# In an attention loop on ScalarE, the next block's exponentials are issued before the current block's scaling

## The chip, the cores and the metric

The kernel runs on one core of one Trainium2 chip. The metric is the device time of one execution of the whole program in microseconds (us): the median of three executions is 4126.3 us (4122.54 to 4128.8). All data is float32.

Engine names: PE is TensorE (matmuls and transposes; PEld its weight loads), DVE is VectorE, ACT is ScalarE, POOL is GpSimd, SP is SyncE, which here only issues DMAs. Each engine works through its own list of instructions in order, and the engines meet by semaphores: `wait_ge(s, v)` holds an engine until semaphore `s` has reached `v`, `then_inc(s, 1)` raises it when the instruction is done.

## The reference

The model is two transformer-like blocks one after the other on 512 tokens of width 1024. The first has gated mixing, dilated attention and a mixture of 32 experts; the second has a recurrent memory (mLSTM) beside a grouped-query attention, and then a layer that gathers rows of two large tables. The change lies in the attention of the second block. After normalising and rotating q and k, it is this:

```python
def _attn_latent(q, k_lat, v_lat, k_ctx, v_ctx):
    B_, G_, R_, L_, DH_ = q.shape                # 1, 2 kv groups, 4 heads each, 512 tokens, 64
    k = jnp.concatenate([k_lat, k_ctx], axis=2)  # 512 + 256 = 768 keys
    v = jnp.concatenate([v_lat, v_ctx], axis=2)
    ...
    def block(qi):
        s = jnp.einsum('bgrqd,bgkd->bgrqk', qi, k) * ATTN_SCALE
        p = jax.nn.softmax(s.astype(jnp.float32), axis=-1).astype(v.dtype)
        return jnp.einsum('bgrqk,bgkd->bgrqd', p, v)
```

So each of 8 heads x 512 queries sees all 768 keys. The softmax needs the maximum of a row, the exponentials with their sum, and a division by that sum.

## The kernel before

The program is a row of stages, each with its own semaphores, and `end_stage` puts a barrier of all engines between two of them: `first_mix`, `first_merge`, `experts`, `second_project`, `second_heads`, `route_peer`. `second_heads` first runs the recurrent memory in six steps and then the attention. Nothing of `route_peer`, not even its loads, starts before the barrier behind the attention.

The attention is cut into 16 pairs (`PAIRS2 = NT * REP`): pair n is one tile of 128 queries (t = n // 4) and one head of each of the two groups (r = n % 4), so 2 x 768 scores for each of 128 queries. For each pair these steps follow one another; the prediction uses the names in bold:

- **scores(n)**, PE, L1772 to L1784: 128 x 1536 scores into three banks of PSUM, `both(n)`. There are two such sets, for even and odd n. It waits until copy(n-2) has emptied the set (`s_aT`, L1776).
- **max(n)**, DVE, L1991 to L1997: the maximum of each row in each group (L1996) and times -1/8 (L1997), for the bias. It raises `s_am`.
- **exp(n)**, ACT, `exponentials`, L1843 to L1852: two activations of 128x768, from PSUM to `pr` in SBUF, with the row sums. It waits for `s_am` (max(n)).
- **den(n)**, DVE, L1999 to L2004: the reciprocals of the sums; raises `s_rd`.
- **scale(n)**, ACT, L1859 to L1863: waits for den(n); two activations of 128x768 in place in `pr`; raises `s_ap`.
- **turn(n)**, PE, L1786 to L1793: waits for scale(n); 12 transposes of 128x128 from `pr` into `both(n)`.
- **copy(n)**, DVE, L2015 to L2018: waits for turn(n); 128x1536 from PSUM to `pT` in SBUF, which empties `both(n)`.
- **attend(n)**, PE, L1795 to L1807: 24 matmuls of `pT` with the values.

The order on each engine is written out by hand. PE: scores(0), scores(1), and then in round n: turn(n), attend(n-1), scores(n+2). DVE: max(0), max(1), den(0), and in round n: copy(n), den(n+1), max(n+2); in rounds 4 to 11 six small operations for the output of the memory ("the memory's normalisation", L2029 to L2031), in rounds 5, 9 and 13 a copy of an output (L2009). ACT before: exp(0), and in round n: scale(n), exp(n+1); in round 2 a square root ahead (L1858), with a table load in front of it and one behind. `pr` has two buffers, by n % 2, so exp(n+1) writes another one than scale(n) works on.

Of the kernel before, what the change touches and what calls it, by code (L numbers as in the profile page):

```python
# [1597 lines left out]
def second_heads(nc, A, K, dram, ident, tri, mod, ps, S, mix):  # L1598
# [6 lines left out]
    with ExitStack() as ctx:  # L1605
# [41 lines left out]
        PAIRS2 = NT * REP  # L1647
# [16 lines left out]
        def both(n):  # L1664

            return ps[:, 3 * (n % 2):3 * (n % 2) + 3, :].rearrange("p a b -> p (a b)")
# [5 lines left out]
        with nc.Block() as block:  # L1672
            @block.sync
            def _(sp):
                sp.dma_start(negm[:, :, :], K["negm"]).then_inc(s_load, 16)
                sp.dma_start(bg[:, :], A["b_gates_2"].unsqueeze(0).broadcast_to([P, 16])).then_inc(s_load, 16)
                sp.dma_start(mh[:, :], A["mh_norm_w_2"].unsqueeze(0).broadcast_to([P, MH * MD])).then_inc(s_load, 16)
                sp.dma_start(rope[:, :, :, :, :], K["rope"]).then_inc(s_load, 16)
                sp.dma_start(qn[:, 0, :], A["q_norm_w_2"].unsqueeze(0).broadcast_to([P, DH])).then_inc(s_load, 16)
                sp.dma_start(qn[:, 1, :], A["k_norm_w_2"].unsqueeze(0).broadcast_to([P, DH])).then_inc(s_load, 16)  # L1680
# [138 lines left out]
            @block.scalar  # L1819
            def _(act):  # L1820
                act.wait_ge(s_abs, 1)
                act.activation(lf[:, :, :, :], lf[:, :, :, :], ACT.Exp, scale=-1.0).then_inc(s_lf1, 1)
                act.wait_ge(s_one, 1)
                act.activation(lf[:, :, :, :], lf[:, :, :, :], ACT.Ln).then_inc(s_lf2, 1)
                for i in range(len(steps)):
                    lat = i >= NTC
                    c = i - NTC
                    if i == 1:
                        act.wait_ge(s_rq, 1)
                        act.activation(rq[:, :, :], rq[:, :, :], ACT.Sqrt).then_inc(s_sd, 1)  # L1830
                    act.wait_ge(s_e, i + 1)
                    act.activation(e4, e4, ACT.Exp).then_inc(s_ex, 1)
                    if lat:
                        for u in range(8):
                            last = act.activation(lgd[:, u, :], lgd[:, u, :], ACT.Exp, bias=nbias[:, u:u + 1])
                        last.then_inc(s_d, 1)
                        act.wait_ge(s_st, c + 1)
                        act.copy(sT[:, :, :].rearrange("p (a b) s -> p a (b s)", a=2), ps[:, 0:2, :]).then_inc(s_sT, 1)
                act.wait_ge(s_tq, 1)
                act.copy(qT[:, :, :], ps[:, 0:4, :])  # L1840
                act.copy(kT[:, 0:T], ps[:, 4, :])
                act.copy(kT[:, T:], ps[:, 5, 0:TC]).then_inc(s_qT, 1)
                def exponentials(n):  # L1843

                    act.wait_ge(s_am, n + 1)
                    if n >= 2:
                        act.wait_ge(s_at, n - 1)
                        act.wait_ge(s_rd, n - 1)
                    for g in range(AKV):
                        last = act.activation(pr[:, n % 2, g, :], both(n)[:, g * TA:(g + 1) * TA], ACT.Exp, scale=DH ** -0.5,  # L1850
                                              bias=mxq[:, n % 2, g:g + 1], accum_out=dn[:, n % 2, g:g + 1])
                    last.then_inc(s_ae, 1)  # L1852

                exponentials(0)
                for n in range(PAIRS2):
                    if n == 2:
                        act.wait_ge(s_var, 1)
                        act.activation(rs[:, :], rs[:, :], ACT.Sqrt).then_inc(s_sd, 1)  # L1858
                    act.wait_ge(s_rd, n + 1)  # L1859
                    act.wait_ge(s_ae, n + 1)  # L1860
                    for g in range(AKV):
                        last = act.activation(pr[:, n % 2, g, :], pr[:, n % 2, g, :], ACT.Copy, scale=rd[:, n % 2, g:g + 1])
                    last.then_inc(s_ap, 1)  # L1863
                    if n + 1 < PAIRS2:
                        exponentials(n + 1)

            @block.vector
            def _(dve):
# [750 lines left out]
```

## Time and profile before

| | value |
|---|---|
| median of three executions | 4126.3 us (4122.54 to 4128.8) |
| the profiled execution | 4122.54 us, of it span 4120.8 us |
| busy over the span | PE 83%, DVE 48%, POOL 23%, ACT 16% |
| mean granted clock of PE | 0.922 of full |
| the stretch copy(0) to copy(14) in the attention | 112.22 us |

How to read the rows of the section below. A windows row has the stretch in us from the start of the span, its length, the busy time of PE, PEld, DVE, ACT and POOL with the number of instructions, the granted clock of PE (1 is full), the DMA share and GB/s. A grouped row has line, engine, operation, output<-inputs, shape, count, then busy us and mean ns of one, then the idle time of the engine just before them and what ended it. A timeline row has the start in us, the time of the row in us (several like instructions may be merged, with their count behind x), engine, line, operation, output<-inputs, and in brackets how long the engine was idle before it and what ended that. In them `ps` is PSUM, `ko` is `pr` (it lies in that tensor), `h_sq` is `pT`, `h_mxq` the maxima, `h_dn` and `h_rd` the sums and their reciprocals, `h_kT` and `h_qT` keys and queries. SPq is a DMA issued by SP.

### The profile page before, as it was taken

How to read it: one execution, taken by the hardware profiler on the slowest of the kernel's cores; microseconds unless marked ns; L12 is line 12 of the kernel's file. 1: busy time of each engine (PE TensorE's matmuls, PEld its weight loads, DVE VectorE, ACT ScalarE, POOL GpSimd, SP SyncE). 2: the span in 40 equal slices, each digit the busy share in tenths (PEclk: the TensorE clock that was granted, in tenths of full speed). 3: DMA queues.
4: the chain of work that ended last, by engine and by line, in shares of the span. 5: the costliest groups of instructions: out<-in, count | busy, mean ns of one | idle time of the engine just before them, and what ended most of it. 6: DMA issues, size and time to landing. Idle time of an engine off the chain costs nothing. (4 is left out here: it accounts for less than half of the span.)

```text
span 4120.8 us, 37527 instructions
## 1 busy us (share of the span) xinstructions
PE 3426.4 (83%) x11876; PEld 1539.3 (37%) x11877; DVE 1973.6 (48%) x4086; ACT 659.6 (16%) x1532; POOL 932.9 (23%) x811
## 2 busy tenths in 40 slices
PE   7988998587899979999869845778788788888876
PEld 3345443332233323333335434544333233333332
DVE  5834223422333232232244055656666767667676
ACT  1011121000000000000022111412222222222212
POOL 2000000102222221021220040003444444444443
PEclk9999999699999989999989966899999999999998
DMA  9825333469999995597972000038999999999997
GB/s 333 284 87 200 137 115 114 188 229 408 376 364 366 364 412 233 215 363 283 385 262 98 27 0 0 1 150 345 421 415 412 421 408 408 422 403 422 417 421 327
DMA packets 194149, 1157.36 MB, mean 281 GB/s; under 512 B 25659, under 2 KB 27995, under 8 KB 74356
## 3 DMA queue, kind: packets, MB, share of 16 engines
q1 hardware_dynamic: 97140, 565.17, 35.3%
q0 software_dynamic: 80576, 564.05, 33.5%
q10 hardware_dynamic: 16320, 26.75, 2.1%
q8 instruction: 57, 0.93, 0.1%
q14 instruction: 56, 0.46, 0.0%
HBM read 1128.96 MB, written 48.68 MB: 286 GB/s over the span
## 5 line engine op out<-in xcount | busy, mean ns | idle before, releaser
L2462 DVE SCALAR_TENSOR_TENSOR mod<-q_uv,mix 128x1024 f32<-128x1024 f32 x512 | 627.1, 1225 | 391.5 <-DMA q_uv<-in_peer_uv,q_picks 387.0
L1149 PE MATMUL ps<-wt,e_xT 128*64 128x512 f32 x3200 | 729.4, 609 | 97.7 <-DMA wt<-in_w_exp 96.9
L2167 POOL DMA_INDIRECT q_uv<-in_peer_uv,q_picks x512 | 569.5, 1112 | 1053.9 <-PE ps L2259 720.8
L2259 PE MATMUL ps<-q_uv,q_dg 128*128 128x512 f32 x1024 | 518.7, 663 | 144.5 <-ACT q_dg L2336 144.5
L2259 PE MATMUL ps<-q_uv,tri 128*128 128x512 f32 x1024 | 465.4, 608 | 81.3 <-ACT tri L2336 81.3
L1129 POOL COPY wt<-e_land 128x2048 f32<-128x2048 f32 x124 | 237.7, 1917 | 1019.4 <-DMA e_land<-in_w_exp 1019.4
L1149 PEld LDWEIGHTS ps<-wt,e_xT 128*64 128x64 f32 x3200 | 236.9, 140 | 580.5 <-issue 430.0
L2259 PEld LDWEIGHTS ps<-q_uv,q_dg 128*128 128x128 f32 x1024 | 213.1, 213 | 441.1 <-issue 441.1
L1149 PE MATMUL ps<-wt,e_aT 128*64 128x512 f32 x1600 | 356.0, 597 | 21.5 <-ACT e_aT L1202 21.5
L2259 PEld LDWEIGHTS ps<-q_uv,tri 128*128 128x128 f32 x1024 | 194.9, 194 | 348.0 <-issue 347.9
L454 PE MATMUL ps<-hT,wt 128*128 128x512 f32 x640 | 285.1, 602 | 1.5 <-DVE wt L781 1.5
L1284 DVE TENSOR_TENSOR e_yb<-ps,e_bias 128x512 f32<-128x512 f32 x50 | 34.6, 691 | 361.2 <-PE ps L1149 361.2
L1202 ACT COPY e_aT<-ps 128x512 f32<-128x512 f32 x50 | 29.3, 586 | 1109.4 <-PE ps L1137 1109.4
L1149 PEld LDWEIGHTS ps<-wt,e_aT 128*64 128x64 f32 x1600 | 114.5, 137 | 231.0 <-issue 231.0
L454 PEld LDWEIGHTS ps<-hT,wt 128*128 128x128 f32 x640 | 120.8, 192 | 151.0 <-issue 145.1
L2330 ACT ACTIVATE q_ap<-q_ap 128x4 f32<-128x4 f32 x128 | 26.3, 205 | 934.0 <-DVE mod L2462 934.0
L1270 DVE TENSOR_TENSOR e_ut<-ps,e_bias 128x512 f32<-128x512 f32 x50 | 34.6, 692 | 249.8 <-PE ps L1149 249.8
L666 DVE SCALAR_TENSOR_TENSOR x<-mod,small,x 128x512 f32<-128x512 f32 x168 | 129.2, 769 | 32.0 <-DMA mod<-in_w_ada_units 20.2
L1424 PE MATMUL ps<-p_ring,p_hT 128*128 128x512 f32 (+1 forms) x352 | 137.3, 553 | 7.0 <-DMA p_ring<-in_w_in 7.0
L454 PE MATMUL ps<-wt,hT 128*128 128x512 f32 x256 | 116.6, 612 | 0.7 <-ACT hT L556 0.7
L2216 PE MATMUL ps<-q_hT,q_wq 128*128 128x512 f32 x224 | 98.4, 592 | 0.0
L1424 PEld LDWEIGHTS ps<-p_ring,p_hT 128*128 128x128 f32 x352 | 68.3, 195 | 74.5 <-issue 66.3
(439 smaller groups left out, 3402.7 us busy)
## 6 DMA issues: line engine op xcount, KB each, us to landing
wt<-in_w_exp SPq DMA_DIRECT2D x260, 1024.0 KB, 17.5
e_land<-in_w_exp SPq DMA_DIRECT2D x124, 1024.0 KB, 24.4
wt<-in_w_in_units SPq DMA_DIRECT2D x15, 2048.0 KB, 11.1
mod<-in_w_mod_units SPq DMA_DIRECT2D x48, 512.0 KB, 5.8
scratch_xs<-const_zeros SPq DMA_DIRECT2D x8, 2080.0 KB, 9.4
mod<-in_w_ada_units SPq DMA_DIRECT2D x32, 512.0 KB, 7.5
p_ring<-in_w_in SPq DMA_DIRECT2D x7, 2048.0 KB, 10.6
e_xg<-scratch_xs ACTq DMA_DIRECT2D x104, 128.0 KB, 7.3
```

What stands on the lines that cost most here:

```text
L454: last = nc.tensor.matmul(ps[:, j, :], lhs, rhs, start=(k == 0), stop=(k == kt - 1))
L666: last = dve.scalar_tensor_tensor(at, quarter[:, q, kk, :], cs[:, v, k:k + 1], at, ALU.mult, ALU.add)
L1129: nc.gpsimd.tensor_copy(wt[:, 8 + u], land[:, u]).then_inc(s_cp[u], 1)
L1149: ins = nc.tensor.matmul(ps[64 * h:64 * h + 64, at, :], lhs[:, k % 4, 64 * (k // 4):64 * (k // 4) + 64], wt[:, u, a, h * W:(h + 1) * W], s ...
L1202: nc.scalar.copy(dst, ps[:, at, :].rearrange("p (k q) -> p k q", k=4)).then_inc(kept, 1)
L1270: link(dve.tensor_tensor(ut[:, :], ps[:, U, :], bias[:, 1, :], ALU.add))
L1284: dve.tensor_tensor(yb[:, :], ps[:, Y, :], bias[:, 2, :], ALU.add).then_inc(s_y, 1)
L1424: last = nc.tensor.matmul(ps[:, m % NBANK, 0:rhs.shape[1]], lhs, rhs, start=(k == 0), stop=(k == KD - 1))
L2167: pool.indirect_dma_start(out=uv[:, n % NR, :, :].rearrange("p a d -> p (a d)"), out_offset=None, in_=A["peer_uv"], in_offset=bass.Indirec ...
L2216: last = nc.tensor.matmul(ps[:, 6 + c, :], wq[:, h % 2, k, c * NK:(c + 1) * NK], hT[:, k, :], start=(k == 0), stop=(k == KD - 1))
L2259: last = nc.tensor.matmul(acc(t)[:, c, :], dg(n), uv[:, n % NR, 1, c * W:(c + 1) * W], start=fresh, stop=closing)
L2462: dve.scalar_tensor_tensor(junk[:, n % 2, :], uv[:, n % NR, 0, :], 1.0, mix[:, tile_of(k), :], ALU.mult, ALU.mult, accum_out=ap[:, k % 2, ...
```

## The change

In round n, ACT now issues exp(n+1) ahead of scale(n) and its two waits. Nothing else is touched. In the changed kernel the scaling's line is L1864.

```diff
@@ -1856,13 +1856,13 @@
                     if n == 2:
                         act.wait_ge(s_var, 1)
                         act.activation(rs[:, :], rs[:, :], ACT.Sqrt).then_inc(s_sd, 1)
+                    if n + 1 < PAIRS2:
+                        exponentials(n + 1)
                     act.wait_ge(s_rd, n + 1)
                     act.wait_ge(s_ae, n + 1)
                     for g in range(AKV):
                         last = act.activation(pr[:, n % 2, g, :], pr[:, n % 2, g, :], ACT.Copy, scale=rd[:, n % 2, g:g + 1])
                     last.then_inc(s_ap, 1)
-                    if n + 1 < PAIRS2:
-                        exponentials(n + 1)
```

ScalarE's list from the start of the attention, before (L1850 is one group of exp, x2 for a pair's two groups; L1862 scale; L1858 the square root in round 2):

```order
L1842 COPY h_kT<-ps 128x256
L1850 ACTIVATE ko,h_dn<-ps,h_mxq 128x768 x2
L1862 ACTIVATE ko<-ko,h_rd 128x768 x2
L1850 ACTIVATE ko,h_dn<-ps,h_mxq 128x768 x2
L1862 ACTIVATE ko<-ko,h_rd 128x768 x2
L1850 ACTIVATE ko,h_dn<-ps,h_mxq 128x768 x2
L1858 ACT_TABLE_LOAD
L1858 ACTIVATE h_rs<-h_rs 128x16
L1862 ACTIVATE ko<-ko,h_rd 128x768 x2
L1850 ACT_TABLE_LOAD
L1850 ACTIVATE ko,h_dn<-ps,h_mxq 128x768 x2
L1862 ACTIVATE ko<-ko,h_rd 128x768 x2
```

The same place on ScalarE in the changed kernel (L1864 is scale):

```order
L1842 COPY h_kT<-ps 128x256
L1850 ACTIVATE ko,h_dn<-ps,h_mxq 128x768 x4
L1864 ACTIVATE ko<-ko,h_rd 128x768 x2
L1850 ACTIVATE ko,h_dn<-ps,h_mxq 128x768 x2
L1864 ACTIVATE ko<-ko,h_rd 128x768 x2
L1858 ACT_TABLE_LOAD
L1858 ACTIVATE h_rs<-h_rs 128x16
L1850 ACT_TABLE_LOAD
L1850 ACTIVATE ko,h_dn<-ps,h_mxq 128x768 x2
L1864 ACTIVATE ko<-ko,h_rd 128x768 x2
```

exp(0) and exp(1) now stand together at the start, each later scale(n) stands behind exp(n+1), and the two table loads stand with only the square root between them. At the end scale(14) and scale(15) stand together. The lists of PE, DVE, POOL and SP are the same.

## Rows read from the trace of the kernel before

**Rows 1.** Windows view, from copy(0) to copy(14).

```profile
2567.26:2679.48 112.22, 86.87 (x612) 58.80 (x614) 68.63 (x109) 52.16 (x84) 0.00 (x0) 0.85 0.00 1
```

**Rows 2.** Groups by line and shape, attention only: exp, scale and copy.

```profile
L1850 ACT ACTIVATE ko<-ps,h_mxq 128x768 f32<-128x768 f32 x32 | 28.5, 896 | 46.4 <-DVE h_mxq L1997 46.4
L1862 ACT ACTIVATE ko<-ko,h_rd 128x768 f32<-128x768 f32 x32 | 28.1, 926 | 22.4 <-DVE h_rd L2004 22.4
L2018 DVE COPY h_sq<-ps 128x1536 f32<-128x1536 f32 x16 | 28.1, 1755 | 11.2 <-PE ps L1792 11.0
```

**Rows 3.** Timeline of one round, n = 6, from copy(6) to copy(7).

```profile
2613.20 1.75 DVE L2018 COPY h_sq<-ps 128x1536 f32<-128x1536 f32 x1
2615.01 2.31 PE L1781 MATMUL ps<-h_kT,h_qT 64*128 64x512 f32 x8 [2.17 <-DVE h_sq L2018]
2615.06 1.76 ACT L1862 ACTIVATE ko<-ko,h_rd 128x768 f32<-128x768 f32 x2 [2.52 <-DVE h_rd L2004]
2617.24 1.53 PE L1792 MATMUL ps<-ident,ko 128*128 128x128 f32 x12
2617.35 1.76 DVE L1996 TENSOR_REDUCE h_mxq<-ps 128x2 f32<-128x1536 f32 x1 [2.33 <-PE ps L1781]
2618.70 1.53 PE L1803 MATMUL ps<-h_sq,zr 128*64 128x128 f32 x24
2619.22 0.34 DVE L2029 TENSOR_SCALAR mix<-mix,h_mv,h_rs 128x128 f32<-128x128 f32 x1
2619.35 0.90 ACT L1850 ACTIVATE ko<-ps,h_mxq 128x768 f32<-128x768 f32 x1 [2.53 <-DVE h_mxq L1997]
...
2620.96 0.29 DVE L2031 TENSOR_TENSOR mix<-mix,ko 128x128 f32<-128x128 f32 x1
2621.02 0.20 ACT L1850 ACTIVATION_READ_ACCUMULATOR ko<-ps,h_mxq 128x1 f32 x1
2621.28 1.76 DVE L2018 COPY h_sq<-ps 128x1536 f32<-128x1536 f32 x1
```

**Rows 4.** Timeline of the opening, from max(1) to scores(2).

```profile
2560.52 1.76 DVE L1996 TENSOR_REDUCE h_mxq<-ps 128x2 f32<-128x1536 f32 x1 [0.77 <-PE ps L1781]
...
2562.58 1.76 ACT L1862 ACTIVATE ko<-ko,h_rd 128x768 f32<-128x768 f32 x2 [0.92 <-DVE h_rd L2004]
2564.25 0.88 ACT L1850 ACTIVATE ko<-ps,h_mxq 128x768 f32<-128x768 f32 x1
...
2564.40 2.82 PE L1792 MATMUL ps<-ident,ko 128*128 128x128 f32 x12 [3.91 <-ACT ko L1862]
...
2567.26 1.76 DVE L2018 COPY h_sq<-ps 128x1536 f32<-128x1536 f32 x1 [4.71 <-PE ps L1792]
...
2569.07 4.20 PE L1781 MATMUL ps<-h_kT,h_qT 64*128 64x512 f32 x8 [1.85 <-DVE h_sq L2018]
```

**Rows 5.** Timeline of copy(1), table load and scores(3), and of scores(7).

```profile
2576.05 1.76 DVE L2018 COPY h_sq<-ps 128x1536 f32<-128x1536 f32 x1 [0.79 <-PE ps L1792]
...
2577.19 1.28 ACT L1858 ACT_TABLE_LOAD   x1
...
2577.97 2.31 PE L1781 MATMUL ps<-h_kT,h_qT 64*128 64x512 f32 x8
...
2604.42 4.20 PE L1781 MATMUL ps<-h_kT,h_qT 64*128 64x512 f32 x8 [2.86 <-DVE h_sq L2018]
```

**Rows 6.** Timeline of the end: copy(14) to the next stage's first load.

```profile
2679.48 1.75 DVE L2018 COPY h_sq<-ps 128x1536 f32<-128x1536 f32 x1
...
2681.33 1.76 ACT L1862 ACTIVATE ko<-ko,h_rd 128x768 f32<-128x768 f32 x2 [0.45 <-DVE h_rd L2004]
2683.14 2.82 PE L1792 MATMUL ps<-ident,ko 128*128 128x128 f32 x12 [3.25 <-ACT ko L1862]
...
2686.00 1.76 DVE L2018 COPY h_sq<-ps 128x1536 f32<-128x1536 f32 x1 [4.71 <-PE ps L1792]
...
2691.06 0.33 SPq L2136 DMA_DIRECT2D q_uv<-in_w_out_units  x1
```

**Rows 7.** Timeline of PE: scores(11), after the same idle time.

```profile
2639.61 2.31 PE L1781 MATMUL ps<-h_kT,h_qT 64*128 64x512 f32 x8 [2.86 <-DVE h_sq L2018]
```

## The prediction

> **What bounds the kernel now.** I read the page first, then the windows, the groups by line, and last the timeline of single rounds. The page's chain that ended last names no line of the attention, since it is cut at the barrier; so this stage has to be read by itself. That its time counts in full is seen at its end: copy(15) starts at 2686.00, and the next stage's first load is issued at 2691.06, after the barrier [rows 6]. DMA share over the loop is 0.00 [rows 1]: there is no transfer beside the stage that could hide a longer one.
>
> Inside the loop no engine is full: in 112.22 us from copy(0) to copy(14) PE is busy 86.87, DVE 68.63 and ACT 52.16 [rows 1]. 14 rounds take 112.22, so 8.02 each. What sets the pace is a ring that goes over the engines. In [rows 3] it is: copy(6) starts 2613.20; scores(8), which needs the set that copy(6) empties, starts 2615.01; max(8) 2617.35; the memory's normalisation 2619.22 to 2621.25; copy(7) 2621.28. DVE does copy, max and the small work in order and waits only for scores. ACT stands beside that ring: scale(7) (2615.06 to 2616.82) and turn(7) (2617.24 to 2618.77) are done 2.5 us before DVE comes to copy(7).
>
> The rows that decide this case are those on what exp waits for. The 16 pairs of exp have 46.4 us of idle time before them, all ended by the maxima [rows 2]. And the order in time within [rows 3] is scale(7) at 2615.06, but exp(8) only at 2619.35, because max(8) starts at 2617.35. In the round shown, the exponentials that are now to stand first become possible 4.3 us after the scaling that they are put in front of.
>
> **The change part by part.** No instruction is added or removed, the two table loads included. One ring is closed anew. exp(n+1) waits for max(n+1), that for scores(n+1), that for copy(n-1), that for turn(n-1), and that for scale(n-1). Before, this chain ended in scale(n+1) by way of den(n+1): it had two rounds to run through. Now scale(n) is queued behind exp(n+1) on ACT, so the same chain leads from scale(n-1) to scale(n): one round. Behind the waiting exp stand scale, then turn and attend on PE, copy on DVE and again scores.
>
> Price of a round, start to start:
> - copy(n-1) to scores(n+1): 2613.20 to 2615.01, 1.81 [rows 3]; 1.92 where the attend in front of it runs at half clock, 2576.05 to 2577.97 [rows 5]. I take 1.87.
> - scores to max: 2615.01 to 2617.35, 2.34, at full clock [rows 3]. At half clock the matmuls alone take 4.20 instead of 2.31 [rows 4, 5], so 4.23.
> - max to exp: 2617.35 to 2619.35, 2.00 [rows 3].
> - exp to the next activation: 2619.35 to 2621.22, the end of the last read of the sums, 1.87 [rows 3]; den(n) is long done. I take 1.88 with the step to the next instruction.
> - scale to turn: 2681.33 to 2683.14, 1.81 [rows 6]; the opening has 1.82 [rows 4].
> - turn to copy: 2683.14 to 2686.00, 2.86, at half clock [rows 6]; the same in [rows 4]. At full clock the transposes take 1.53 [rows 3], with the same step of 0.04 behind them 1.57.
>
> What is hidden: attend (1.53) runs beside the copy (1.76). den stands on DVE between copy and max while scores run. The memory's normalisation (2.03 us) starts 1.87 after max starts and now lies beside exp, scale and turn, which give DVE 2.00 + 1.88 + 1.81 + 1.57 = 7.3 us from the start of max to the next copy; so it leaves the path, and its 8 x 2 us are already in the 112.22 that I take off. The table loads (1.28 each [rows 5]) and the square root fall between scale(1) and exp(3), where ACT waits about ten us for max(3); without that cover they would cost some 2.6 once.
>
> Everything at full clock: 1.81 + 2.34 + 2.00 + 1.88 + 1.81 + 1.57 = 11.41 us a round. Everything at half clock: 1.92 + 4.23 + 2.00 + 1.88 + 1.81 + 2.86 = 14.70.
>
> Which clock? The granted clock over the loop is 0.85 [rows 1], a mix of its two levels, 2.4 and 1.2 GHz. In the new round PE has nothing to do from the end of scores to turn: 2.34 + 2.00 + 1.88 + 1.81 = 8.03 from the start of scores, less 2.31 to 4.20 of scores, is 3.8 to 5.7 us of idle time. Before, transposes after idle times of 3.91 and 3.25 us both took 2.82, the half clock [rows 4, 6]; scores after 2.86 us idle took 4.20 once and 2.31 once [rows 5, 7]. So I take turn at half clock each time. Scores come some 4.7 us after turn began; in the two rows of that kind they took 4.20 (after turn(0)) and 2.31 (after turn(1)) [rows 4, 5], and I take the middle between 2.34 and 4.23, 3.28.
>
> The Trainium skill, "TensorE: Matmul & The Clock Gate", section "HAM oscillation — how this bites in real kernels", says that a loop of matmul bursts with a long wait between them falls back to the throttled clock in each wait and starts each burst cold, every time. By that rule the round would be nearer 14.70 than 11.41. The trace agrees for the two long waits it has.
>
> The sum: 1.87 + 3.28 + 2.00 + 1.88 + 1.81 + 2.86 = 13.70 a round, x14 = 191.8, for 112.2 before: +79.6. The opening: scale(0) ran at 2562.58; now exp(1) must come first, at max(1)'s start 2560.52 + 2.00, and scale(0) 1.88 later, 2564.40: +1.8 [rows 4]. The end is as before: scale(15) has no exponentials in front of it and waits for den(15) after copy(14), as in [rows 6]. In all +81.4. The profiled execution took 4122.5, so 4204; it is the lowest of the three, 3.8 below their median, and I leave that in the range.
>
> With turn alone at half clock the round is 12.81, +69 and 4191.
>
> **The rivals.**
> - The clock stays up. For it: scores at full clock after 2.86 us idle [rows 7]. Against: the new idle time is longer than each of those that ended in half clock. 14 x 11.41 = 159.7, +49.3 with the opening: 4172.
> - Half clock throughout: a burst of turn and attend too short to bring the clock back, as scores(2) at 4.20 [rows 4]. 14 x 14.70 = 205.8, +95.4: 4218.
> - The wait costs nothing, only the order does: the maxima are at hand when ACT comes to exp, and scale is only later by the exponentials, 14 x 1.88 = 26: 4149. It would need max(n+1) to be done before den(n). [Rows 3] has den(7) before 2615.06 and max(8) after 2617.35, so it is against it.
> - Faster. Exponentials put first run in the idle time ahead of scale (22.4 us [rows 2]), den comes sooner and scale never waits. It works from the point where exp's maxima are ready before scale's reciprocal; then each round could shed what exp spends behind scale, at most a scale pair, 1.76 us x 15 = 26: 4096. For it: exp(1), which started at 2564.25, straight behind scale(0), although max(1) was done at 2562.5 [rows 4]. Against: that is the only such pair; the others waited for the maxima, and den(7) is held up by copy(6), not by exp(7).
> - The change does nothing, since a wait would force the old order anyway: not so, as the waits of exp(n+1) are all met without scale(n), and the list on ACT is another.
>
> **How the numbers follow.** The forecast (turn slow, scores mixed; 4188 to 4214 by itself) has 0.74, half clock throughout 0.13, full clock 0.08, the exponentials' time only 0.02, faster 0.02, nothing 0.01. The first is the predicted time, 4204. The range 4178 to 4220 reaches towards both clock cases and takes in the 3.8 us of the median; it leaves out the full-clock figure itself and the small cases. A measurement of this kernel can tell about 0.2%, 8 us, from no change. Slower by more: 0.74 + 0.13 + 0.08 + 0.02 = 0.97; within: 0.01; faster: 0.02.
>
> **What would show it.** The 14 rounds from copy(0) to copy(14) near 190 us. Idle time before scale gone, since scale follows exp without a wait; idle time before exp up from 46.4 to about 14 x (13.7 - 3.6) = 140 us, still ended by the maxima. Copy waits for turn in each round; turn starts after 4 to 6 us idle and takes 2.8. All other stages equal within a few us. Wrong would be: copies that don't wait for turn, turn at 1.53 in most rounds (then 4172 to 4180), or a time that differs in another stage.

## The result and the profile after

The changed kernel takes 4203.18 us (median of four, 4201.19 to 4205.2); the kernel before, timed beside it, 4126.35 us. The ratio is 1.0185, 95% interval 1.0173 to 1.0198: 77 us slower. The forecast was 4204. In a later group of runs, on the chip with the experiments, the ratio was 1.0185 again (1.0168 to 1.0202; 4200.77 beside 4124.02).

The windows row of the changed kernel, from copy(0) to copy(14), answers to [rows 1]:

```profile
2572.09:2761.46 189.37, 108.18 (x594) 80.40 (x596) 68.79 (x108) 52.04 (x87) 0.00 (x0) 0.65 0.00 0
```

The 14 rounds take 189.37 us for 112.22, 13.53 each for 8.02. DVE and ACT took the same time for theirs (68.8 and 52.0 us busy); PE is busy 21 us longer with the same work, at a granted clock of 0.65 for 0.85. The groups of exp, scale and copy answer to [rows 2]; the last row is turn's transposes:

```profile
L1850 ACT ACTIVATE ko<-ps,h_mxq 128x768 f32<-128x768 f32 x32 | 28.5, 896 | 143.0 <-DVE h_mxq L1997 143.0
L1864 ACT ACTIVATE ko<-ko,h_rd 128x768 f32<-128x768 f32 x32 | 28.0, 928 | 4.8 <-DVE h_rd L2004 4.8
L2018 DVE COPY h_sq<-ps 128x1536 f32<-128x1536 f32 x16 | 28.1, 1757 | 83.1 <-PE ps L1792 76.7 <-issue 6.4
L1792 PE MATMUL ps<-ident,ko 128*128 128x128 f32 x192 | 43.9, 416 | 85.0 <-ACT ko L1864 85.0
```

The idle time before exp rose from 46.4 to 143.0 us, all of it ended by the maxima. That before scale fell from 22.4 to 4.8, the one wait left before scale(15). And copy, which hardly waited for turn before (11.0 us), now waits 76.7 us for it, and turn 85.0 us for scale: the ring has moved from copy, scores, max, normalisation, copy to one that goes over ACT as well, and over PE twice. Round 6 in the timeline answers to [rows 3]:

```profile
2652.24 2.83 PE L1803 MATMUL ps<-h_sq,zr 128*64 128x128 f32 x24
2652.35 1.76 DVE L2018 COPY h_sq<-ps 128x1536 f32<-128x1536 f32 x1 [3.81 <-PE ps L1792]
...
2655.00 2.48 PE L1781 MATMUL ps<-h_kT,h_qT 64*128 64x512 f32 x8
2657.52 1.76 DVE L1996 TENSOR_REDUCE h_mxq<-ps 128x2 f32<-128x1536 f32 x1 [3.34 <-PE ps L1781]
...
2659.51 0.90 ACT L1850 ACTIVATE ko<-ps,h_mxq 128x768 f32<-128x768 f32 x1 [10.08 <-DVE h_mxq L1997]
...
2661.28 1.75 ACT L1864 ACTIVATE ko<-ko,h_rd 128x768 f32<-128x768 f32 x2
2663.09 2.82 PE L1792 MATMUL ps<-ident,ko 128*128 128x128 f32 x12 [5.61 <-ACT ko L1864]
2665.84 2.83 PE L1803 MATMUL ps<-h_sq,zr 128*64 128x128 f32 x24
2666.00 1.76 DVE L2018 COPY h_sq<-ps 128x1536 f32<-128x1536 f32 x1 [4.58 <-PE ps L1792]
```

Beside the chain copy, scores, max, exp, scale, turn, copy only small work still runs: attend, den and the memory's normalisation. The first row is the one to note: attend(5) takes 2.83 us at half clock (1.53 at full clock, [rows 3]), runs on past the copy beside it, and scores start at 2655.00, 2.65 us after copy and not 1.8.

The last scale and turn answer to [rows 6]:

```profile
2763.32 1.76 ACT L1864 ACTIVATE ko<-ko,h_rd 128x768 f32<-128x768 f32 x2 [4.78 <-DVE h_rd L2004]
2765.14 1.53 PE L1792 MATMUL ps<-ident,ko 128*128 128x128 f32 x12 [0.95 <-ACT ko L1864]
```

Scale(15) again waits for den(15); turn(15) now comes after 0.95 us of idle time and takes 1.53.

### The profile page after: what moved, and what is told of

Same layout as the page of the kernel before. It is cut to its first block and busy times, and to the rows that moved or that the text cites. A ratio compares the mean times of both kernels' runs of the same rounds, so it can differ in the third digit from the quotient of the medians.

```text
span 4205.0 us, 37527 instructions
## 1 busy us (share of the span) xinstructions
PE 3455.8 (82%) x11876; PEld 1566.1 (37%) x11877; DVE 1977.0 (47%) x4086; ACT 657.9 (16%) x1532; POOL 939.2 (22%) x811
## 5 line engine op out<-in xcount | busy, mean ns | idle before, releaser
L2259 PE MATMUL ps<-q_uv,tri 128*128 128x512 f32 x1024 | 474.0, 618 | 88.1 <-ACT tri L2336 88.0
L1792 PE MATMUL ps<-ident,ko 128*128 128x128 f32 x192 | 43.9, 416 | 85.0 <-ACT ko L1864 85.0
```

The source lines that it names most:

```text
L1792: last = nc.tensor.transpose(both(n)[:, at:at + P], pr[:, n % 2, g, j * P:(j + 1) * P], ident[:, :])
L2259: last = nc.tensor.matmul(acc(t)[:, c, :], dg(n), uv[:, n % NR, 1, c * W:(c + 1) * W], start=fresh, stop=closing)
```

## The experiments

Theory: the exponentials' wait for the maximum, now in front of scale, closes a ring over ACT in one round; its price is made of the steps of the ring and of PE's clock, which falls in the idle time that the ring leaves. The rivals are that the price goes with the work put in front, or that the clock has nothing to do with it. "PE filled", "half of exp ahead", "attend last" and the last row were timed beside the kernel before at 4123.87 us, the other four at 4124.02. "Loop" is the time from copy(0) to copy(14) in the profiled execution.

| kernel | median us | ratio to before (95%) | loop us | granted clock |
|---|---|---|---|---|
| before | 4124 | | 112.2 | 0.85 |
| changed, again | 4200.8 | 1.0185 (1.0168 to 1.0202) | 188.7 | 0.66 |
| PE filled | 4177.9 | 1.0131 (1.0114 to 1.0148) | 158.5 | 1.00 |
| half of exp ahead | 4182.0 | 1.0143 (1.0126 to 1.0160) | 169.7 | 0.76 |
| attend last | 4205.7 | 1.0199 (1.0182 to 1.0216) | 191.2 | 0.62 |
| attend last, PE filled | 4187.9 | 1.0153 (1.0136 to 1.0170) | 175.7 | 0.77 |
| even rounds only | 4157.7 | 1.0083 (1.0066 to 1.0099) | 148.1 | 0.73 |
| changed, normalisation ahead of max | 4199.7 | 1.0187 (1.0170 to 1.0204) | 188.8 | 0.67 |
| before, normalisation ahead of max | 4103.0 | 0.9947 (0.9931 to 0.9964) | 90.6 | 0.93 |

### PE kept busy

Against the changed kernel; `s_ae` is raised by exp(n+1), which has by then read the PSUM set that the added transposes write:

```diff
                     if n + 2 < PAIRS2:
                         scores(n + 2)
+                        pe.wait_ge(s_ae, n + 2)
+                        for _ in range(36):
+                            nc.tensor.transpose(both(n + 1)[:, 0:P], ident[:, :], ident[:, :])
```

> The changed kernel, with 36 transposes of the identity in each round on PE between scores(n+2) and turn(n+1), into the PSUM set that exp(n+1) has already read; nothing uses their result. At full clock they take 36 x 0.127 = 4.6 us of the 5.6 us that PE is idle there. Theory: of the 77 us, some 30 are half clock of turn and attend, brought on by that idle time. Then turn takes 1.53, attend 1.53, scores start 1.81 after copy, and a round is 1.81 + 2.35 + 2.00 + 1.77 + 1.81 + 1.57 = 11.3 instead of 13.5: 14 x 2.2 = 30 less, about 4173 (a few more if the first rounds are still at half clock, where the filling takes 8.5 us and holds turn up). Rival: the clock is beside the point and the whole is the ring; then the time stays at 4203 or above, with rounds of 13.5.

Measured: 4177.91 us, every round 11.29 to 11.35 us, granted clock 1.00. One round of PE in the timeline (L1819 are the added transposes):

```profile
2650.55 1.53 PE L1803 MATMUL ps<-h_sq,zr 128*64 128x128 f32 x24
...
2652.52 2.31 PE L1781 MATMUL ps<-h_kT,h_qT 64*128 64x512 f32 x8 [0.44 <-DVE h_sq L2021]
2654.76 4.15 PE L1819 MATMUL ps<-ident 128*128 128x128 f32 x36
...
2660.44 1.53 PE L1792 MATMUL ps<-ident,ko 128*128 128x128 f32 x12 [1.53 <-ACT ko L1867]
```

Turn and attend take 1.53 us each and scores start 1.81 after copy. So with more work on PE the loop is 31 us shorter (158.5 for 189.4), and 46.3 us of the loop's 77.2 are left: that is the ring at full clock, the other 31 are the clock. Of the 2.2 us that a round loses by the clock, turn to copy has 1.3, copy to scores (attend in front of them) 0.65, and scores to max 0.26. This divides the time of the changed kernel; the kernel before was not at full clock either (0.85). In the medians the gain is 23 us (4200.8 to 4177.9, in two groups of runs) rather than 31. A part of the gap lies outside the attention: from max(0) to copy(15) the profiled executions differ by 30.2 us (204.7 of "changed, again", 174.5), as wholes by 27.6 (4203.8 and 4176.25), as the stages behind the attention, in which nothing was changed, took 2.6 us longer in the second. The intervals of some 7 us to either side of both medians leave room for the rest.

The Trainium skill, "TensorE: Matmul & The Clock Gate", section "HAM oscillation — how this bites in real kernels", says that each burst behind a long wait starts cold, and the trace agrees: all 14 turns behind 5.6 us of idle time took 2.82 us, and with that time filled all 14 took 1.53.

### Half of the exponentials ahead

Against the changed kernel, cut to the calls; `exponentials` now takes the groups that it is to do, and raises `s_ae` behind the second:

```diff
                     if n + 1 < PAIRS2:
-                        exponentials(n + 1)
+                        exponentials(n + 1, [0])
...
                     last.then_inc(s_ap, 1)
+                    if n + 1 < PAIRS2:
+                        exponentials(n + 1, [1])
```

> The changed kernel, but only the first of the two exponentials of exp(n+1) stands ahead of scale(n), with its wait for max(n+1); the second stands behind scale(n). Theory: the wait in front of scale is the cost, not the exponentials' time, so half of the moved work keeps nearly all of the loss: a round falls by the one exponential, 0.88 us, from 13.5 to 12.6, 14 x 0.88 = 12 less, about 4191. Rival: the cost goes with the amount of work put ahead; then half of the 77 us goes, about 4165.

Measured: 4182.01 us, 9 better than expected and 17 short of the rival. Behind the first (13.6 us) the rounds alternate between 11.7 and 12.1 to 12.4 us; in ACT's rows of one round the half pair stands with its wait in front of scale (L1865), the other half beside turn:

```profile
2659.75 0.90 ACT L1850 ACTIVATE ko<-ps,h_mxq 128x768 f32<-128x768 f32 x1 [8.69 <-DVE h_mxq L2000]
...
2660.64 1.75 ACT L1865 ACTIVATE ko<-ko,h_rd 128x768 f32<-128x768 f32 x2
2662.29 0.89 ACT L1850 ACTIVATE ko<-ps,h_mxq 128x768 f32<-128x768 f32 x1
2662.45 2.82 PE L1792 MATMUL ps<-ident,ko 128*128 128x128 f32 x12 [4.73 <-ACT ko L1865]
```

Half the work in front keeps 58 of 77 us: the wait is what costs. From exp to scale 0.89 us is left of 1.77, as expected. The rest of the gain is clock, half a us a round in the mean (copy to scores 2.06 for 2.46, scores to max 2.48 for 2.61): with 4.73 us idle instead of 5.61, turn still takes 2.82, but the clock is back earlier behind it, in every second round in time for attend (attend(7) takes 1.53 us, and scores start 1.81 after copy(8)).

### Scores ahead of attend

Against the changed kernel:

```diff
                     turn(n)
-                    if n >= 1:
-                        attend(n - 1)
                     if n + 2 < PAIRS2:
                         scores(n + 2)
+                    if n >= 1:
+                        attend(n - 1)
```

> The changed kernel, with scores(n+2) ahead of attend(n-1) on PE. Theory: in the changed kernel attend takes up to 3.4 us at half clock behind turn, longer than the copy beside it, so scores start 2.6 us after copy and not 1.8. With scores first, they start at 1.81: 0.8 us less in 12 rounds, -10 us, 4193 at the same clock; and since attend now fills a part of the idle time in front of turn (2.2 to 4.1 us idle instead of 5.6) the clock may come up as well, down to a round of 11.3 and 4173. Rival: attend is hidden beside the copy, as the prediction had it: 4203.

Measured: 4205.74 us, no gain. The expectation failed, and one of its figures was wrong from the start: no attend of the changed kernel takes 3.4 us, the longest took 2.83. Timeline of one round on PE, with max on DVE:

```profile
2667.47 4.20 PE L1781 MATMUL ps<-h_kT,h_qT 64*128 64x512 f32 x8 [1.91 <-DVE h_sq L2018]
2671.60 2.65 PE L1803 MATMUL ps<-h_sq,zr 128*64 128x128 f32 x24
2671.71 1.76 DVE L1996 TENSOR_REDUCE h_mxq<-ps 128x2 f32<-128x1536 f32 x1 [4.22 <-PE ps L1781]
...
2677.28 2.79 PE L1792 MATMUL ps<-ident,ko 128*128 128x128 f32 x12 [3.03 <-ACT ko L1864]
```

Scores do start 1.81 us after copy, in all 14 rounds. But PE now stands idle between turn and scores (1.91 us), and scores, which took 2.31 to 2.54 us behind turn and attend in all rounds but the first, take 4.20 us in 11 of the 14. In the mean of the rounds the place gave 0.65 us (copy to scores) and a faster turn 0.48, and the slower scores took 1.26: 13.66 us a round for 13.53. So attend behind turn, though late, seems to be what had PE back at full clock within scores; that is read from the order of the rows, and no run shows it by itself.

### Scores ahead of attend, and PE kept busy

Against the kernel of the experiment above:

```diff
                     if n >= 1:
                         attend(n - 1)
+                    if n + 2 < PAIRS2:
+                        pe.wait_ge(s_ae, n + 2)
+                        for _ in range(26):
+                            nc.tensor.transpose(both(n + 1)[:, 0:P], ident[:, :], ident[:, :])
```

> The changed kernel with scores ahead of attend on PE and 26 transposes of the identity behind attend, whose results nothing uses, so that PE is busy until turn. Theory: scores first alone brought nothing since scores then ran at half clock (4.20 instead of 2.31), not since attend's place was without effect; with PE kept busy all runs at full clock and attend (1.53) is shorter than the copy beside it in either place, so the round is 11.3 us and the time that of the filled kernel, 4175 to 4178. Rival: scores first has a cost of its own (copy or max held up by it): above 4185.

Measured: 4187.91 us, above the rival's 4185; the theory's 4178 fails. PE's rows of one round (L1820 the added transposes):

```profile
2675.82 3.01 PE L1781 MATMUL ps<-h_kT,h_qT 64*128 64x512 f32 x8 [1.91 <-DVE h_sq L2022]
2678.76 2.83 PE L1803 MATMUL ps<-h_sq,zr 128*64 128x128 f32 x24
...
2681.51 4.20 PE L1820 MATMUL ps<-ident 128*128 128x128 f32 x26
...
2682.63 1.75 ACT L1868 ACTIVATE ko<-ko,h_rd 128x768 f32<-128x768 f32 x2
2685.55 1.48 PE L1792 MATMUL ps<-ident,ko 128*128 128x128 f32 x12
```

The windows rows of the same round have the granted clock, third from the end, on both sides of the change within scores, and over the added transposes:

```profile
2675.82:2677.00 1.18, 1.18 (x6) 0.67 (x6) 0.01 (x1) 0.00 (x0) 0.00 (x0) 1.00 0.00 0
2677.50:2681.50 4.00, 3.94 (x27) 2.92 (x26) 2.53 (x5) 0.64 (x1) 0.00 (x0) 0.50 0.00 0
2681.51:2685.71 4.20, 4.20 (x30) 4.20 (x29) 1.15 (x4) 2.87 (x6) 0.00 (x0) 0.72 0.00 0
```

Two things show in them. The clock fell while scores ran, although the one idle time of any length before was the 1.91 us between turn and scores; it did so in the last 12 of the 14 rounds, scores took 2.47 to 3.91 us there, and over the loop the clock is 0.77. And the added transposes, at half clock for a part, last until turn: scale is done at 2684.38, turn starts 1.17 us later, behind them. With these two the round adds up. It is 1.23 us longer in the mean than that of the filled kernel (12.55 for 11.32), of which scores to max has 0.81 and scale to turn 0.46; copy to scores (1.81), max to exp (2.00) and exp to scale (1.77) are as there. So the rival has the number and not the cause: neither copy nor max is held up. Scores first cost what the clock took, and the added transposes the rest. Why the clock falls here, with idle times below 2 us, and not in the filled kernel stays open.

### Even rounds only

Against the kernel before:

```diff
+                    if n % 2 == 0:
+                        exponentials(n + 1)
                     act.wait_ge(s_rd, n + 1)
...
                     last.then_inc(s_ap, 1)
-                    if n + 1 < PAIRS2:
+                    if n % 2 == 1 and n + 1 < PAIRS2:
                         exponentials(n + 1)
```

> exp(n+1) ahead of scale(n) in the even rounds only, in the odd rounds behind it as before. Theory (the wait closes a one-round ring, round by round): only the 7 steps from an odd copy to the even one after it (1 to 2, ..., 13 to 14) go over exp and scale, 11.3 at full to 12.6 us at half clock for turn; before they took 54.9 us together, now 79 to 88; the other 7 stay as before. So +24 to +33, and +1.7 in the opening: 4150 to 4160. Rival (once scale is ever late everything behind it is late, or the clock stays down from then on): nearly the whole loss, 4190 and more.

Measured: 4157.7 us, within the theory's span. The seven steps from an odd copy to the next take 12.6 to 13.9 us, the others 6.7 to 8.8. In ACT's rows round 4 (scale behind exp) and round 5 (scale ahead, L1864 both times) stand side by side; the last row is exp(6), behind scale(5):

```profile
2612.12 1.75 ACT L1864 ACTIVATE ko<-ko,h_rd 128x768 f32<-128x768 f32 x2
...
2618.71 1.76 ACT L1864 ACTIVATE ko<-ko,h_rd 128x768 f32<-128x768 f32 x2 [4.83 <-DVE h_rd L2006]
...
2622.99 0.90 ACT L1850 ACTIVATE ko<-ps,h_mxq 128x768 f32<-128x768 f32 x1 [2.53 <-DVE h_mxq L1999]
```

Half of the rounds cost 34 of 77 us. The loss is charged round by round, where the wait stands in front of scale, and doesn't spread.

### The normalisation ahead of max, in both kernels

The same edit in each:

```diff
                     if n + 1 < PAIRS2:
                         denominators(n + 1)
-                    if n + 2 < PAIRS2:
-                        maximum(n + 2)
                     if n == 3:
...
                             link(dve.tensor_tensor(at, at, om[:, u // MH, (u % MH) * MD:(u % MH + 1) * MD], ALU.mult))
+                    if n + 2 < PAIRS2:
+                        maximum(n + 2)
```

In the kernel before:

> The kernel before, with the memory's normalisation (rounds 4 to 11) ahead of max(n+2) on DVE instead of behind it. Theory: the pace of the kernel before is the ring copy, scores, max, normalisation, copy; 2.03 us of normalisation fit into the 2.3 us that DVE waits for scores. So 8 rounds fall from 8.1 to the 6.1 to 6.3 us of rounds 1 to 3: -16 us or a little more, 4110 (to 4105 where the clock comes up too). Rival: these rounds are paced by scale, turn or PE, and the time stays at 4126.

In the changed kernel:

> The changed kernel with the memory's normalisation ahead of max(n+2), the same edit that took about 20 us off the kernel before. Theory: in the changed kernel the normalisation lies beside exp, scale and turn, off the ring, and DVE waits for turn anyway; moving it changes nothing, 4203 +- 4. Rival: the normalisation is still in the ring; then 8 x 2 = 16 less, 4187.

Measured: 4102.99 us in the kernel before, 21 less; 4199.68 in the changed kernel, 1 less and within its interval. Between two copies of the faster one, DVE has hardly a wait left:

```profile
2622.16 1.76 DVE L2018 COPY h_sq<-ps 128x1536 f32<-128x1536 f32 x1
...
2624.20 0.17 DVE L2004 RECIPROCAL h_rd<-h_dn 128x2 f32<-128x2 f32 x1 [0.28 <-ACT ko L1850]
2624.28 0.33 DVE L2027 TENSOR_SCALAR mix<-mix,h_mv,h_rs 128x128 f32<-128x128 f32 x1
...
2626.00 0.29 DVE L2029 TENSOR_TENSOR mix<-mix,ko 128x128 f32<-128x128 f32 x1
2626.38 1.76 DVE L1996 TENSOR_REDUCE h_mxq<-ps 128x2 f32<-128x1536 f32 x1
2628.25 1.76 DVE L2018 COPY h_sq<-ps 128x1536 f32<-128x1536 f32 x1
```

The normalisation lies in the time of scores, and 9 of the 14 rounds are 6.0 to 6.1 us; the loop is 90.6 us for 112.2. That is more than 8 x 2.03 = 16 us. The clock went from 0.85 to 0.93 too: scores took 4.20 us once in the loop, for three times and once 3.71 in the kernel before, which is about 5 us. The same edit is worth nothing in the changed kernel, since its ring passes DVE by at that point. Both rings are thus shown by what they do and don't react to. This kernel is faster than both: ratio 0.9947 to the kernel before.

## Why the prediction was right, and which of its steps was not

The mechanism held. The time, 4204 for 4203.18, is closer than the sum deserves: the forecast added 81.4 us to the profiled execution, 4122.5, and the medians differ by 76.8, from 4126.35. The sum was 4.6 too high and its base 3.8 too low, and within the sum two wrong terms nearly cancel. Start to start, means over the 14 rounds of the changed kernel:

| term | predicted | measured |
|---|---|---|
| copy to scores | 1.87 | 2.46 |
| scores to max | 3.28 | 2.61 |
| max to exp | 2.00 | 2.00 |
| exp to scale | 1.88 | 1.77 |
| scale to turn | 1.81 | 1.80 |
| turn to copy | 2.86 | 2.89 |
| round | 13.70 | 13.53 |

- *What bounds the kernel.* Held. The ring of the kernel before is confirmed by the moved normalisation, and the stage counts in full: from max(0) to copy(15) it grew by 77.6 us (205.8 for 128.2), the medians by 76.8. The two profiled executions as wholes differ by more, 84.3 us (4206.81 and 4122.54): some 3 more ahead of max(0) and 3.5 behind copy(15), where nothing was changed. "Changed, again", at 4203.8, has 76.4 in the stage.
- *The new ring, one round instead of two.* Held: exp waits 143.0 us for the maxima (about 140 named), scale follows it without a wait in 15 of 16 rounds, and the even-rounds kernel charges the cost round by round.
- *"What is hidden: attend runs beside the copy."* This step failed. It was sized at full clock. At half clock it takes up to 2.83 us beside a copy of 1.76, and scores start 0.6 us later in the mean than predicted, 14 x 0.59 = +8.3 us. The row for it was there in part: scores(3) at 1.92 behind a slower attend.
- *Scores at the middle of its two clock levels.* Mis-sized the other way: 2.61 for 3.28, -9.4 us. The first scores of the loop ran at half clock (4.23 from their start to max), the other 13 took 2.34 to 2.58: behind turn and the late attend PE is back at full clock when they begin or soon after (in round 6 the granted clock is 0.50 at 2655.00 and 1.00 from 2655.40). The two errors cancel and come from one cause, that the half clock falls on turn and attend rather than on turn and scores. The middle between the two rows had no ground. They were not of one kind: behind turn(0) no attend stands, and scores(2) at 4.20 came after 1.85 us idle [rows 4]; scores(3) at 2.31 came behind turn(1) and attend(0) [rows 5], as in every later round. And scores(2) took 4.20 in one execution of the changed kernel and 2.31 in "changed, again".
- *exp to scale.* I counted to the end of the last read of the sums; the next activation starts before that has ended: 1.77, -1.5 us. It was the one term that I took from the end of a row and not from a start to a start.
- *Turn at half clock each time.* Held: 2.82 us in all 14 rounds, each time behind 5.60 or 5.61 us of idle time.
- *The opening.* +1.8 named, +1.7 measured (copy(0) 8.42 us behind max(1), for 6.74).
- *The end as before.* Not quite: turn(15) at full clock, 1.3 us less.
- *The normalisation and the table loads leave the path.* Held for the first by the experiment in the changed kernel. The two loads with the square root took from 2583.68 to 2587.89 and exp(3) came at 2592.73; they are hidden.
- *The rivals.* Full clock, 4172, did not come about in this kernel; the filled kernel shows what it would have been, 4178. Nor did half clock throughout: the loop's clock is 0.65, and scores are at 2.34 to 2.58 in 13 of 14 rounds. What it had right is that turn and attend stay at half clock together. The two in which the maxima are at hand, the cheap and the fast one, fall with 143.0 us of waits for them; and half of the exponentials ahead kept three quarters of the loss.

## What to carry to other kernels

Before an instruction is put ahead of another on the same engine, ask when its own wait is met: with its data only ready after the other's, it doesn't fill a gap but adds its whole producer chain to the ring, each round. Count how many rounds a chain of waits spans before and after; halving that number took the round from 8.0 to 13.5 us here, with no instruction added. Look for work to put into a wait among what needs nothing from it: the normalisation was such work, and gave 21 us.

## What the runs showed of the hardware

- PE's clock made 31 of the 77 us in the loop, and some 23 in the medians: the same transposes took 1.53 us with PE kept busy and 2.82 behind 5.61 us of idle time, and 36 transposes per round whose results nothing uses made the kernel that much faster.
- Less idle time did not mean more clock. With scores first, PE had less of it before turn (3.03 instead of 5.61 us in the round shown) and more before scores (1.91 instead of none), and the clock over the loop was 0.62 for 0.65. With added transposes behind it as well, it fell from 1.00 to 0.50 while scores were running.
- An activation that follows another starts before the read of the sums behind the first has ended: 1.77 us from exp to scale for two activations of 0.90 and 0.89 with two reads of 0.2.
- With the two table loads around one square root, the second load started 1.42 us after the square root had ended, with no wait that the profile shows; before, with scale between them, there was no such gap. The first three rows are the kernel before, the others the changed kernel:

```profile
2578.48 0.21 ACT L1858 ACTIVATE h_rs<-h_rs 128x16 f32<-128x16 f32 x1
2578.61 1.74 ACT L1862 ACTIVATE ko<-ko,h_rd 128x768 f32<-128x768 f32 x2
2580.37 1.28 ACT L1850 ACT_TABLE_LOAD   x1
...
2583.68 1.28 ACT L1858 ACT_TABLE_LOAD   x1
...
2584.97 0.22 ACT L1858 ACTIVATE h_rs<-h_rs 128x16 f32<-128x16 f32 x1
...
2586.61 1.28 ACT L1850 ACT_TABLE_LOAD   x1 [1.42 <-issue]
```
